# The sample queries' 256 largest scores, found in two half rows instead of one

## The edit

The copy of the scores is made as two half rows: keys 0 to 543 of query q on partition q, keys 544 to 1087 on partition 64 + q. The 32 rounds run on 128 partitions by 544 columns and write each round's 8 values side by side, so that each half ends with its own sorted list of 256. Then the second half's lists are copied to the first 64 partitions, element i of one list is paired with element 255 - i of the other by a maximum, and the minimum over the pairs is the 256th largest of the whole row. `select` and everything behind it are as before.

```diff
--- before.py
+++ after.py
@@ -47,6 +47,7 @@
 TOPK_P = SEQ // 4
 TOPK_S = 256
 KEYS = PAST + NS
+HALF = KEYS // 2
 QK_SCALE = HD ** -0.5
 WI_SCALE = (HD ** -0.5) * (NIH ** -0.5)
 
@@ -465,6 +466,9 @@
         kxT = ktbuf.rearrange("p (b k) -> p b k", b=2)
         srelu = prob[:, 0:1024].rearrange("p (q k) -> p q k", q=2)
         work = ktbuf[:, 0:KEYS]
+        top_work = ktbuf[:, 0:HALF]
+        tops = ktbuf[:, KEYS:KEYS + TOPK_S]
+        tops_other = ktbuf[0:NS, KEYS + TOPK_S:KEYS + 2 * TOPK_S]
         eqb = ktbuf[:, KEYS:2 * KEYS]
         k_r = kraw.rearrange("p (g d) -> p g d", g=NPG)
         v_r = vraw.rearrange("p (g d) -> p g d", g=NPG)
@@ -2286,12 +2290,21 @@
                 v.tensor_tensor(score[0:NS, PAST:KEYS], score[0:NS, PAST:KEYS], C("nkb")[0:NS],
                                 ALU.add).then_inc(sc_read, 1)
                 dve.wait_ge(sc_read, 1)
-                link(v.tensor_copy(work[0:NS, :], score[0:NS, :]))
+                v.tensor_copy(top_work[0:NS, :], score[0:NS, 0:HALF])
+                link(v.tensor_copy(top_work[NS:P, :], score[0:NS, HALF:KEYS]))
 
             def tk(it):
-                link(v.max(small[0:NS, 24:32], work[0:NS, :]))
+
+                found = tops[:, 8 * it:8 * it + 8]
+                link(v.max(found, top_work))
                 if it < TOPK_S // 8 - 1:
-                    link(v.match_replace(work[0:NS, :], small[0:NS, 24:32], work[0:NS, :], FMIN))
+                    link(v.match_replace(top_work, found, top_work, FMIN))
+                    return
+
+
+                link(v.tensor_copy(tops_other, tops[NS:P, :]))
+                link(v.tensor_tensor(tops[0:NS, :], tops[0:NS, :], tops_other[:, ::-1], ALU.max))
+                link(v.tensor_reduce(small[0:NS, 31:32], tops[0:NS, :], AX_X, ALU.min))
 
             def sel(_):
                 dve.wait_ge(pa_tmm, 8)
```

## The computation

```python
def _dsa_attend(q, qi, wi, qpos, kidx, gather_kv, topk):
    s = jnp.einsum('bthd,bsd->bths', qi.astype(f32), kidx.astype(f32)) * (IDX_DIM ** -0.5)
    score = jnp.einsum('bths,bth->bts', jax.nn.relu(s), wi.astype(f32)) * (N_IDX_HEADS ** -0.5)
    causal = jnp.arange(L, dtype=jnp.int32)[None, :] <= qpos[:, None]
    score = jnp.where(causal[None], score, jnp.finfo(f32).min)
    _, idx = lax.top_k(score, topk)
...
    prob = jax.nn.softmax(logits, axis=-1)
    out = jnp.einsum('btkgs,btskd->btkgd', prob, v_sel.astype(f32))
```

## Baseline

| | |
|---|---|
| time, median of 3 runs | 1895.68 us |
| the profiled execution: span | 1900.4 us |
| TensorE matmuls busy | 1766.1 us (93%) |
| VectorE busy | 1150.0 us (61%) |
| ScalarE busy | 877.8 us (46%) |
| GpSimd busy | 118.4 us (6%) |
| DMA | 365.49 MB, mean 192 GB/s |

### Profiler output for the unedited kernel

How to read it: one execution, slowest core, us unless ns; L and a number is a source line. 1 busy time by engine, 2 the same in 40 slices (tenths; PEclk the granted TensorE clock), 3 DMA queues, 4 the chain that set the end, 5 groups by cost and what they waited for, 6 DMA issues and landing times.

```text
span 1900.4 us, 23168 instructions
## 1 busy us (share of the span) xinstructions
PE 1766.1 (93%) x9602; PEld 1503.6 (79%) x9602; DVE 1150.0 (61%) x1367; ACT 877.8 (46%) x980; POOL 118.4 (6%) x75
## 2 busy tenths in 40 slices
PE   5999888766999999999999999999999999996998
PEld 3899778655787878898699988888888888873998
DVE  3885646788882312332344377887887888884433
ACT  3342355535433434421123356676666666663322
POOL 0100002422320010000000000000000000000000
PEclk9999898877999999999999999999999999997999
DMA  7454333321444536357364568999998999994440
GB/s 227 112 133 124 106 87 87 94 86 67 125 125 133 177 114 208 97 155 269 115 168 133 178 222 287 358 364 302 341 336 291 339 342 349 339 310 127 119 117 28
DMA packets 385912, 365.49 MB, mean 192 GB/s; under 512 B 18389, under 2 KB 361477, under 8 KB 383689
## 3 DMA queue, kind: packets, MB, share of 16 engines
q1 hardware_dynamic: 381704, 345.07, 58.5%
q0 software_dynamic: 4096, 18.88, 2.8%
HBM read 353.19 MB, written 10.72 MB: 191 GB/s over the span
## 4 chain that ended last, share of the span: by engine, by line
PE 82%; DVE 11%; ACT 3%; issue 2%; DMA 1%; SPq 0%; POOL 0%; DVEq 0%; ACTq 0%
PE psum L1628 23%; PE psum L790 19%; PE psum L803 9%; PE psum L1615 7%; PE psum L865 6%; PE psum L752 2%; PE psum L1793 2%; PE psum L773 2%; PE psum L1815 2%; PE psum L1556 1%; PE psum L1790 1%; DVE weights_low L2150 1%; PE psum L858 1%; DVE arena L2294 1%; ACT weights_high L1876 1%
## 5 line engine op out<-in xcount | busy, mean ns | idle before, releaser
L1053 DVE TENSOR_TENSOR weights_low<-arena,weights_high 128x2048 fp32r<-128x2048 f32 x192 | 439.2, 2291 | 96.8 <-ACT weights_high L908 96.6
L1628 PE MATMUL psum<-input_high,weights_high 128*128 128x320 f32 x1264 | 411.1, 325 | 48.9 <-ACT arena L1939 24.9
L908 ACT ACTIVATE weights_high<-arena 128x2048 fp32r<-128x2048 f32 x192 | 367.5, 1915 | 107.2 <-PE psum L803 57.2
L1628 PE MATMUL psum<-input_low,weights_high 128*128 128x320 f32 x1264 | 399.6, 316 | 0.0
L1628 PE MATMUL psum<-input_high,weights_low 128*128 128x320 f32 x1264 | 399.0, 316 | 0.0
L1628 PEld LDWEIGHTS psum<-input_high,weights_high 128*128 128x128 f32 x1264 | 246.1, 195 | 66.2 <-ACT arena L1939 30.1
L1628 PEld LDWEIGHTS psum<-input_low,weights_high 128*128 128x128 f32 x1264 | 246.5, 195 | 1.1
L1628 PEld LDWEIGHTS psum<-input_high,weights_low 128*128 128x128 f32 x1264 | 245.8, 194 | 0.1
L790 PE MATMUL psum<-weights_high,gathered_high 128*128 128x512 f32 x512 | 212.8, 416 | 1.3 <-DVE weights_low L1053 1.3
L2150 DVE TENSOR_TENSOR weights_low<-arena,weights_high 128x1024 fp32r<-128x1024 f32 x128 | 150.7, 1219 | 103.2 <-ACT weights_high L1876 103.2
L1876 ACT ACTIVATE weights_high<-arena 128x1024 fp32r<-128x1024 f32 x162 | 161.9, 1050 | 100.6 <-PE psum L1628 62.4
(11 more groups left out here) (325 smaller groups left out, 2309.2 us busy)
## 6 DMA issues: line engine op xcount, KB each, us to landing
arena<-in_w SPq DMA_DIRECT2D x384, 512.0 KB, 5.6
arena<-in_w_in SPq DMA_DIRECT2D x64, 1024.0 KB, 5.7
arena<-in_w_out SPq DMA_DIRECT2D x16, 1024.0 KB, 6.0
arena<-in_w_ple_gate SPq DMA_DIRECT2D x16, 1024.0 KB, 6.5
arena<-in_w_br_rnn SPq DMA_DIRECT2D x8, 1024.0 KB, 5.4
arena<-in_w_br_attn SPq DMA_DIRECT2D x8, 1024.0 KB, 5.3
branch_spill<-arena SPq DMA_DIRECT2D x14, 320.0 KB, 6.3
arena<-branch_spill SPq DMA_DIRECT2D x1, 4480.0 KB, 16.5
```

The lines of the kernel that those rows point to most:

```text
L908: nc.scalar.activation(stage[m % STG][0][:], mslots[m % MRING], ACT.Identity).then_inc(s["high"], 1)
L1053: v.tensor_tensor(lo[:], mslots[m % MRING], hi[:].bitcast(F32), ALU.subtract).then_inc(s["split"], 1)
L1628: last = mm(acc[0:m, 0:T], x[:, P * k:P * k + m], y[:], start=(k == 0 and n == 0), stop=(k == KD - 1 and n == 2))
```

## Measured

The edit hardly moved the run time (-0.15%).

The changed kernel takes 1893.74 us (median of 20 runs, 1887.41 to 1896.70) against 1896.72 (20 runs, 1892.46 to 1900.68). The ratio is 0.9985, 95% interval 0.9978 to 0.9992: 3.0 us between the medians, where 11.7 had been forecast.

What follows compares the result with a forecast made beforehand. VectorE was taken to set the pace from 380 to 428 us, TensorE nearly full from 475 to 575. Gains of 6.7, about 2 and 3 us made 11.7 us less: 1884 us, range 1876 to 1890.

Steps and rivals of the forecast that it cites:

- A round costs its own length, and half the columns halve most of it: All 32 rounds on VectorE: MAX8 and MATCH_REPLACE8 at about 1.02 ns a column, each round 1.12 us shorter, 36 us in all.
- Of the four rounds of an attention step, one stands ahead of the logits' addition and one ahead of the convolution; both are on this path: First stage, first three attention steps: two rounds a step save time in full, 6 x 1.12 = 6.7 us.
- The fourth about 2 us: Fourth attention step, in the first stage: its rounds give about 2 us, beside 6.7 us from the three steps before.
- The other two run while ScalarE makes the next gates: The other two of a step's four rounds: VectorE waits for ScalarE afterwards anyway, so shortening them was counted as no gain.
- In the second stage no more can be won than TensorE's idle time, 3.7 us, of which I take 3: 475 to 575 us, TensorE busy 96.3 of 100 us: its idle time of 3.7 us caps the gain, 3 us counted.
- The added pieces land where VectorE has slack by then, or cost up to 1 us: Second copy, cross-partition copy, reversed maximum and reduce: about 2 us of work, once, hidden in VectorE's slack or costing up to 1 us.
- The strongest way to the other side: Moved rounds put more small VectorE copies under GpSimd's weight splits, 2.2 us each over eight steps: 1902 us; slower given 0.03.

## Looking back

### Why the prediction was wrong

It forecast 1884 us (1876 to 1890), 11.7 us less; the kernel got 3.0 us faster, 1896.72 to 1893.74 over 20 runs each. The direction and the cost of a round were right, the size was not.

**The main cause: VectorE's total in this stage is not what sets the pace, only a few of its places do.** The change took 35 us from VectorE (80.3 to 45.1 us of rounds), and up to the output copy of the last of the eight attention steps this was worth 5.4 us. With 31 of the 32 rounds left out of the kernel before, 79 us of work, the same stretch got only 9.2 us shorter. Of the four rounds in a step, the last one, ahead of the next step's addition to the logits, carries most of it: with these eight rounds alone left out it was 7.2 us, with the eight ahead of the convolution left out 2.1, with the sixteen behind the probabilities left out 1.8. Behind that stretch the changed kernel then lost 2.4 us.

The forecast missed by 8.6 us, and four terms share this about equally: 2.4 us for the rounds ahead of the convolution, 1.9 for the fourth step, 2.4 for the second stage, 2.4 for the end. The rounds ahead of the addition gave 0.4 more than was forecast.

**A round costs its own length, and half the columns halve most of it: right.** 1.12 us less per round was forecast from a slope of 1.02 ns a column; MAX8 went from 1280 to 721 ns, MATCH_REPLACE8 from 1268 to 709: 1.12 us.

**"Of the four rounds of an attention step, one stands ahead of the logits' addition and one ahead of the convolution; both are on this path": the step that failed.** The second of them is not. Six rounds in the first three steps were to give 6.7 us; these steps gave 4.7. The three ahead of the logits' addition were on the path (1.03, 1.59 and 1.12 us less). Those ahead of the convolution gave 0.32, 0.32 and 0.29: ScalarE starts at the same moment with the exponentials and the copy of the convolution's input, and was done 0.4 us ahead of the round in the kernel before (401.23 and 401.66 us in the second step). The end of ScalarE's last copy and the start of the convolution's first instruction on VectorE there:

```profile
401.02 0.21 ACT L1928 ACTIVATE arena<-psum 128x64 f32<-128x64 f32 x1
```

```profile
401.66 0.17 DVE L2402 COPY arena<-arena 128x3 f32<-128x3 f32 x1
```

With this round left out altogether, the piece of the first four steps that holds it got 1.89 us shorter; halved it got 1.75 shorter. The trace of before held the sign: no idle time ahead of the convolution, but ScalarE's last copy ending 0.4 us ahead of it. I had looked at which wait ends last, not at how far behind the second-last is.

**"The fourth about 2 us": missed.** The fourth step gained 0.82 us up to its normalisation and gave nearly all of it back by its output copy, where VectorE now waits 3.35 us for TensorE (0.45 before). From the copy of the scores to this output copy 4.79 us were won, 8.7 forecast.

**"The other two run while ScalarE makes the next gates": right.** The idle time behind the two rounds after the probabilities grew from 3.30 to 5.54 us, and with these 16 rounds left out the stretch from the scores' copy to the end of the selection's work on TensorE got only 1.6 us shorter (267.98 to 266.36).

**"In the second stage no more can be won than TensorE's idle time, 3.7 us, of which I take 3": the 3 missed.** From the fourth to the eighth step's output copy 0.64 us was won (0.40 in the mean of three executions that are the same up to there), and with 31 rounds gone 1.54. Idle time of TensorE is a ceiling, and most of it was not the rounds': 1.88 us of it stood behind the selection. With the last round of each step left out TensorE waited 1.88 us there too, because the selection's scan, which starts under GpSimd's second weight split, ended 2.28 us behind that split with the round and without it.

**"The added pieces land where VectorE has slack by then, or cost up to 1 us": a term mis-sized, and a clock not thought of.** From the eighth output copy to the second group's transposes the changed kernel takes 20.69 us, the one of before 18.33. Two parts make up nearly all of these 2.36 us. TensorE's wait for the weights' low part, which stands behind the selection on VectorE, is 2.63 in place of 1.88 us. The merge of the two sorted lists (copy, maximum, minimum) takes 3.3 us in front of it (2.50 for a maximum of 64 by 256), but with the merge left out only 0.68 us comes back, since the scan then meets GpSimd's second split and takes 4.43 in place of 2.42 us. The other part is TensorE's clock: busy times in the wait and in the 24 multiplications behind it, first of the kernel before, then of the changed one (the stretch, its length, TensorE's multiplications, its weight loads, VectorE, ScalarE and GpSimd busy, the granted clock, DMA share, GB/s):

```profile
569.37:571.25 1.88, 0.00 (x1) 0.03 (x1) 1.85 (x5) 1.52 (x2) 0.95 (x1) 1.00 0.12 45
571.25:575.00 3.75, 3.75 (x26) 3.74 (x27) 3.29 (x3) 2.35 (x3) 0.00 (x0) 1.00 0.80 217
```

```profile
557.88:560.51 2.63, 0.00 (x0) 0.03 (x1) 2.42 (x6) 1.75 (x2) 1.34 (x1) 0.98 0.11 27
560.51:565.76 5.25, 5.25 (x26) 5.24 (x27) 3.35 (x3) 2.09 (x3) 0.00 (x0) 0.69 0.87 263
```

The 24 multiplications took 5.25 us, 3.76 before, where the clock had stayed at 1.00: 1.5 us. That the change causes this is not shown. The changed kernel and its two variants (without the merge; with the maximum reading forwards) show it, but so do two of the five kernels with full rows (with one round only, and without the rounds ahead of the convolution), with waits of 1.88 us, while the other three kept the full clock over waits of the same length. The timed runs agree with the sum that includes it (3.07 us; medians 2.98, interval 1.5 to 4.2), but that the two are so close is luck: the work behind these transposes, the same in the kernel before and its four variants, took from 1318.8 to 1325.1 us in their profiled executions.

**The strongest way to the other side**, more small VectorE copies under GpSimd's splits, was the right mechanism at the wrong place: in the steps the two instructions behind the convolution took 2.2 to 2.3 us each before and after alike. In the sixth step one small instruction took 1.47 us, 0.58 before, but VectorE waited 5.62 us for TensorE behind it. On the path it bit only in the merge and the scan. The Trainium skill, page "SBUF — State Buffer", section "Who interferes with whom", says that a VectorE instruction with two SBUF inputs contends with a GpSimd instruction that reads SBUF, that one with a single input outside the two-port modes does not, and that the one which issues first has the shared ports to the end of the instruction. The trace agrees: the maximum took 2.50 us beside a split, the scan 4.44 against 2.42 us alone, and MATCH_REPLACE8 took 0.71 us beside splits as without them.

### What to carry to other kernels

Before a saving on an engine off the bottleneck is priced, take for each place of it the two waits that end last at the next meeting point: the place is worth no more than the distance to the second. Here that was 0.4 us for a round of 2.6. An engine that starts at the same signal is the first suspect. Idle time of the bottleneck engine is a ceiling, not an estimate; find out which instruction ends each piece before counting it. To learn what work is worth where, leave it out place by place: up to the eighth step's output copy, eight rounds at one place gave 7.2 us, eight at another 2.1, and sixteen at a third 1.8. And compare piece by piece, not by one sum: taken to the end of the selection the eight ahead of the convolution seem to give only 0.6 us, as TensorE's clock happened to fall there in that execution.

### What the runs showed of the hardware

TensorE's granted clock fell from the upper of its two levels to the lower (1.2 GHz) for some 3 us after waits of 1.9 to 2.6 us in five of the eight kernels (in the run without the merge it averaged 0.59 from 564 to 566 and 0.55 from 566 to 568 us) and not in the three others, whose wait was 1.88 us; each was profiled once. Where it fell, the 24 multiplications behind the wait took 5.25 to 5.30 us in place of 3.76. What tells the kernels apart was not found. A `tensor_tensor_scan` of 64 by 1088 takes 2.42 us alone and 4.4 when it starts under a GpSimd split; it then ended 2.3 us behind the split. Reading a list in reverse cost nothing that can be seen (2.50 against 2.58 us forwards, both beside a split; alone it wasn't measured).
